# When the weights of expert slots 7 to 9 are asked for, in a decoder layer with 32 experts on one core

### Which function is being tuned?

```python
def hierarchical_moe(h, lp):
    B, T, D = h.shape
    hf = h.reshape(B * T, D)
    lg = (hf @ lp['w_group_router'] + lp['b_group_router']).astype(F32)
    pg = jax.nn.softmax(lg, axis=-1)
    gsel = jnp.argmax(lg, axis=-1)
    ...
    top_v, top_i = lax.top_k(le_sel, TOP_K)
    top_w = jax.nn.softmax(top_v, axis=-1)
    ...
    for gi in range(N_GROUPS):
        hg = jnp.einsum('nd,edf->nef', hf, lp['w_exp_gate'][gi])
        hu = jnp.einsum('nd,edf->nef', hf, lp['w_exp_up'][gi])
        act = jax.nn.silu(hg) * hu * gate[:, gi, :, None].astype(hf.dtype)
        out = out + jnp.einsum('nef,efd->nd', act, lp['w_exp_down'][gi])
    return out.reshape(B, T, D)
```

### Which lines change?

SyncE asks for the weights of slots 7, 8 and 9 together, once the first two gathers have landed (before: slots 7 and 8 after the last transposes of the normed rows, slot 9 after the last router logits). The fillers behind the counts of rows per expert are 4, not 6. VectorE computes the list of experts of further blocks after it has brought the first three halves of transposed rows to SBUF, not before.

```diff
@@ -832,10 +832,11 @@
             sp.wait_ge(s_hn[0], 48)
             sp.wait_ge(s_hn[1], 32)
             sp.wait_ge(full, place[("xT3", 1, 1)] + 1)
-            for i in range(7, 9):
+            done(sp, ("route", 1))
+            for i in range(2):
+                sp.wait_ge(s_gx[i], 16)
+            for i in range(7, 10):
                 load_expert(i, i, s_wgu[i], s_wd[i])
-            done(sp, ("route", 1))
-            load_expert(9, 9, s_wgu[9], s_wd[9])
             sp.wait_ge(s_gx[NXG - 1], 16)
             sp.wait_ge(s_eid, 1)
             load_expert(10, 10, s_wgu[10], s_wd[10])
@@ -1721,7 +1722,7 @@
             mm(o[:, 0:NE], onesm[0:NS], Mk[0:NS, 4, :], False, True)
             close()
             done(pe, ("slots",))
-            kept_busy(bank(("slots",)), 6)
+            kept_busy(bank(("slots",)), 4)
             done(pe, ("counts",))
             bX, bG, bA, bY = [banks[0], banks[7], banks[1]], [banks[2], banks[6]], banks[3], [banks[4], banks[5]]
 
@@ -2679,27 +2680,27 @@
             link(dve.reciprocal(m1, m1))
             link(tt(cw[0], m1, psel, ALU.mult))
             link(tt(cw[1], cw[0], ee, ALU.mult))
+            bX, bG = [banks[0], banks[7], banks[1]], [banks[2], banks[6]]
+
+            def rows_out(n):
+                p, i = n // 2, n % 2
+                dve.wait_ge(s_pX, n + 1)
+                g = gains[:, 3, 4 * i:4 * i + 4].unsqueeze(2).to_broadcast([P, 4, P])
+                tt(xTe[p % 2][:, 4 * i:4 * i + 4, :], bX[n % 3][:, :].rearrange("p (k n) -> p k n", k=4), g, ALU.mult) \
+                    .then_inc(s_vx, 1)
...
+            for n in range(3):
+                rows_out(n)
             link(tt(big, cum.unsqueeze(1).to_broadcast([P, OVER, NE]),
                     iota[:, 0:OVER].unsqueeze(2).to_broadcast([P, OVER, NE]), ALU.is_le))
             link(dve.tensor_reduce(eid[:, 0:OVER], big, X, ALU.add))
             link(ts(eid[:, 0:OVER], eid[:, 0:OVER], float(NE - 1), None, ALU.min))
             link(dve.tensor_copy(eid[:, OVER:OVER + 1], cum[:, NE - 1:NE]))
             dve.tensor_copy(eidI, eid).then_inc(s_eid, 1)
-            bX, bG = [banks[0], banks[7], banks[1]], [banks[2], banks[6]]
...
-            for n in range(3):
-                rows_out(n)
             for b in range(NE):
                 dve.wait_ge(s_as, b + 1)
                 tt(act_e, silu, bG[b % 2][:, BS:2 * BS], ALU.mult).then_inc(s_vm, 1)
```

More of the change, by code:

```diff
@@ L2681, in _ @@
             link(tt(cw[1], cw[0], ee, ALU.mult))
[L2682 to L2687, removed]
             bX, bG = [banks[0], banks[7], banks[1]], [banks[2], banks[6]]
@@ L2702, in _ @@
                 rows_out(n)
+            link(tt(big, cum.unsqueeze(1).to_broadcast([P, OVER, NE]),
+                    iota[:, 0:OVER].unsqueeze(2).to_broadcast([P, OVER, NE]), ALU.is_le))
+            link(dve.tensor_reduce(eid[:, 0:OVER], big, X, ALU.add))
+            link(ts(eid[:, 0:OVER], eid[:, 0:OVER], float(NE - 1), None, ALU.min))
+            link(dve.tensor_copy(eid[:, OVER:OVER + 1], cum[:, NE - 1:NE]))
+            dve.tensor_copy(eidI, eid).then_inc(s_eid, 1)
             for b in range(NE):
```

### Where does the old version spend its time?

One profiled execution on the slowest core, in us unless ns is written; L12 is line 12 of the kernel. 1 busy time (PEld: TensorE's weight loads), 2 busy tenths in 40 slices (PEclk: granted clock), 3 DMA queues, 4 the chain that ended last, 5 costly groups with the idle time before them and its releaser, 6 DMA issues.

```text
span 722.4 us, 15702 instructions
## 1 busy us (share of the span) xinstructions
PE 656.6 (91%) x6712; PEld 487.8 (68%) x6712; DVE 339.0 (47%) x714; ACT 213.0 (29%) x583; POOL 107.9 (15%) x138
## 2 busy tenths in 40 slices
PE   6999999999988989897899999999998999999933
PEld 5874688888877878786755457775545577777711
DVE  3330025994127978874742231447655422222217
ACT  5340212322525344356312011323211022222224
POOL 0040000000064950000000000000000243433210
PEclk9999999999999999997899999999899899999966
DMA  9932405000210010034033803424659899999545
GB/s 274 367 118 72 161 0 175 1 0 1 66 42 34 4 62 5 5 69 173 11 117 74 346 0 117 120 86 142 238 208 393 330 385 408 405 406 403 228 150 225
DMA packets 44698, 115.98 MB, mean 161 GB/s; under 512 B 10339, under 2 KB 14877, under 8 KB 43324
## 3 DMA queue, kind: packets, MB, share of 16 engines
q1 hardware_dynamic: 39172, 104.30, 39.7%
q0 software_dynamic: 4864, 8.53, 3.2%
q10 hardware_dynamic: 592, 2.13, 0.7%
HBM read 107.98 MB, written 16.25 MB: 172 GB/s over the span
## 4 chain that ended last, share of the span: by engine, by line
PE 82%; DVE 8%; ACT 4%; DMA 3%; issue 2%; SPq 0%; POOL 0%; POOLq 0%; DVEq 0%; ACTq 0%
PE bank L986 61%; PE bank L1745 8%; PE bank L990 5%; PE bank L1759 5%; PE bank L1731 3%; DMA arena<-hn_d,arena 1%; PE bank L1753 1%; DVE arena L2431 1%; DVE arena L2399 1%; ACT arena L1940 1%; DMA arena<-in_x_prompt 1%; ACT arena L1960 1%; DVE arena L2286 1%; DMA arena<-pair_d 1%; DVE arena L2313 1%
## 5 line engine op out<-in xcount | busy, mean ns | idle before, releaser
L986 PE MATMUL bank<-arena 64*64 64x64 f32 (+14 forms) x4912 | 490.5, 305 | 39.7 <-DMA arena<-pair_d 10.9
L986 PEld LDWEIGHTS bank<-arena 64*64 64x64 f32 (+4 forms) x4912 | 355.9, 159 | 163.8 <-issue 99.5
L1745 PEld LDWEIGHTS bank<-arena 128*64 128x64 f32 x1024 | 57.0, 135 | 19.5 <-issue 19.4
L941 POOL DMA_INDIRECT arena<-hn_d,arena x16 | 16.7, 1044 | 322.6 <-DVE arena L2658 298.9
L990 PE MATMUL bank<-arena 128*128 128x128 f32 (+4 forms) x392 | 53.0, 285 | 10.5 <-DMA arena<-in_tables 4.8
L1745 PE MATMUL bank<-arena 128*64 128x128 f32 x1024 | 62.0, 272 | 0.0
L990 PEld LDWEIGHTS bank<-arena 128*128 128x128 f32 (+4 forms) x392 | 46.6, 158 | 22.1 <-issue 6.4
L2694 DVE TENSOR_TENSOR arena<-bank,arena 128x512 f32<-128x512 f32 x32 | 22.1, 692 | 54.7 <-PE bank L1731 54.7
L1861 ACT COPY arena<-bank 128x260 f32<-128x260 f32 x40 | 14.8, 376 | 102.7 <-PE bank L986 102.7
L945 POOL DMA_INDIRECT pair_d<-arena x32 | 31.8, 993 | 60.5 <-ACT arena L2100 51.4
L1759 PE MATMUL bank<-arena 128*64 128x512 f32 x128 | 34.5, 618 | 0.9 <-ACT arena L2096 0.9
(11 more groups left out here) (232 smaller groups left out, 537.6 us busy)
## 6 DMA issues: line engine op xcount, KB each, us to landing
arena<-in_w_exp_gate SPq DMA_DIRECT2D x32, 512.0 KB, 10.9
arena<-in_w_exp_up SPq DMA_DIRECT2D x32, 512.0 KB, 12.7
arena<-in_w_exp_down SPq DMA_DIRECT2D x32, 512.0 KB, 13.8
arena<-in_w_in SPq DMA_DIRECT2D x4, 2048.0 KB, 9.0
arena<-in_x_prompt SPq DMA_DIRECT2D x8, 512.0 KB, 5.5
arena<-in_w_out SPq DMA_DIRECT2D x2, 2048.0 KB, 9.2
arena<-in_cache_mem_k SPq DMA_DIRECT2D x8, 512.0 KB, 8.2
arena<-in_cache_mem_v SPq DMA_DIRECT2D x8, 512.0 KB, 4.0
```

The source lines that it names most:

```text
L941: pool.indirect_dma_start(dst, None, hn_d, bass.IndirectOffsetOnAxis(rows.bitcast(U32), 0), bounds_check=NT - 1, oob_is_err=False).then_in ...
L986: last[0] = pe.matmul(out, lhsT, rhs, start=start, stop=stop, skip_group_check=True)
L1745: ins = pe.matmul(o[BS * g:BS * g + BS, 0:2 * BS].rearrange("p (a f) -> p a f", a=2), rows[:, k, :], w[:, 0:2, lo:lo + BS], start=k == 0, ...
```

### How long did it take before?

| | us |
|---|---|
| median of 3 timed runs | 725.14 |
| lowest and highest | 724.25, 728.23 |
| the profiled execution's own time | 724.36 |
| its span in the profile | 722.4 |

### What was expected?

TensorE waits for gathered rows at the head, and saturated DMA makes the last experts wait for late weights. Head gain -2.9, backlog +5.3 and remaining slack -0.9 sum to +1.5 us: 726.7 us, range 721.6 to 731.5.

### Faster or slower?

The kernel now needs 0.61% more time.

| | before | after |
|---|---|---|
| median of 17 timed runs each, side by side, us | 726.10 | 731.22 |
| lowest and highest | 723.91, 735.72 | 725.25, 735.29 |
| ratio, 95% interval | | 1.0061 (1.004 to 1.0083) |
| the profiled execution's own time | 724.36 | 726.72 |
| its span in the profile | 722.4 | 724.9 |

The changed kernel is slower by 0.6%. The medians lie 5.1 us apart; the ratio with its interval, taken over the fast runs of both, makes it 4.4 us (2.9 to 6.0), and the text goes by it. The two profiled executions lie 2.5 us apart. A part of that must be put right first: the profiled execution after came to the expert stage 0.83 us sooner (its first gather starts at 560.64 against 561.47), before anything that the change touches. From the first gather to the end it is 3.3 us longer, inside the interval.

What follows compares the result with a forecast made beforehand.

Steps and rivals of the forecast that it cites:

- The head's gain: Start of the expert stage: without weights in the way, first gate and up products start at about 569.4, 2.9 us earlier.
- The list of expert ids: Start of the expert stage: moving this list's computation is off the path, so no term in the sum.
- The slack at the last expert before: Last expert: up weights landed at 681.2, products started at 685.0, 3.8 us of slack; the earlier start uses 2.9.
- The backlog: DMA from 585 us on: of 9.6 us of work moved behind, 5.3 us stay, since DMA is saturated from there.
- room to take it up: DMA until 585 us: 15.5 us at 113 GB/s under full rate take up 4.3 us of the delayed work.
- The tail after the last weights: After the last experts' weights: the prediction's sum has no term for a change here.
- within half a per cent, a little above: Whole kernel: 726.7 us forecast; within 0.5% of the time before was given chance 0.57.
- the case that the room up to 585 us isn't used: DMA until 585 us: backlog nearer 9.6 us, about 731 us; slower by over 0.5% had chance 0.30.
- The other way: Last experts: backlog stays under the slack, the head's gain stands, 722.3 us; faster by over 0.5% had chance 0.13.

### Why the direction was right and the size too small

The main cause of the measured 0.6% is a debt of DMA work. The weights of slots 7 to 9 (4.7 MB) were asked for at 566.5 us instead of 554.2, 13.1 us later when counted from the first gather (forecast 13.5). From 553 to 569 us the DMA engines moved 151 GB/s instead of 407, and 2.5 MB of that (6.2 us at 406 GB/s) was never made up, because from 585 us until the last weights are issued, near 670, they are full. It shows 70 us later as a wait for up weights at every one of the last eight experts: from the first gate and up products to the last it took 117.8 us instead of 112.7. With 4.2 MB of down weights left out of the changed kernel the same distance was 112.7 us and the kernel took 722.27 us, beside 724.51 for the kernel before; with the late weights alone it took 728.66 us, ratio 1.0062, the whole loss; with only the fillers and the list changed, 724.56 us, ratio 1.0001.

- **The head's gain, forecast as 2.9 us: the mechanism was right, the size 0.4 us too large.** With no weights in their way the gathered rows should come sooner, and the first gate and up products with them. Measured 2.5 us, from 10.85 to 8.36 us between the first gather and the first products. The second gather took 4.3 us (forecast 4.6, before 8.6). The twelve transposes behind it took 1.49 us instead of the 1.75 forecast, but a wait of 0.66 us for VectorE to bring the transposed rows over was missing in the sum. The Trainium skill, "DMA: Bandwidth & Descriptors", section "Queues, rings and completion order", says that each DMA engine takes turns between the queues that have work for it. The trace of the kernel before agrees: the first gather, issued at 561.5 on GpSimd's queue, landed after 7.6 us at 569.1, ahead of two transfers of slot 9 on SyncE's queue that were issued 3 to 4 us before it and landed at 569.9 and 572.0. So the weights slowed the gathers, but did not hold them behind all that was queued.
- **The list of expert ids, forecast to be off the path: right.** In the changed kernel VectorE computes it from 569.4 to 571.4, beside the first gate and up products (569.0 to 572.7). The wait for VectorE before these was 0.66 us with the list moved and 0.59 with it in its old place, and the two edits without the late weights made 1.0001.
- **The slack at the last expert before, forecast as 3.8 us: right.** Its up weights had landed at 681.2 and its products started at 685.0. That they did not wait for bytes shows in the kernel before with 4.2 MB less to load: from the end of its first group of gate and up products to its last group it took 108.99 us, with all bytes 108.97.
- **The backlog, the DMA work still owed where the engines are full again, forecast as 5.3 us: the term that was mis-sized.** Measured 6.2 us by the bytes. The forecast had 9.6 us of work pushed behind the gathers and 4.3 us of room to take it up; it was 10.1 and 3.9. The last up weights landed 5.6 us later in the span, 6.4 us counted from the first gather, so the last products moved by 6.4 - 3.8 = 2.6 us instead of the forecast 5.3 - 3.8 = 1.5.
- **The tail after the last weights, forecast as unchanged: wrong by 0.7 us in the trace.** After the start of the last gate and up products the changed kernel needed 38.1 us, the one before 37.4. The last down products took 1.9 us where they had taken 1.1:

```profile
692.15 1.86 PE L1760 MATMUL bank<-arena 128*64 128x512 f32 x4 [0.31 <-ACT arena L2097]
```

The same products in the kernel before, at full clock:

```profile
690.28 1.08 PE L1759 MATMUL bank<-arena 128*64 128x512 f32 x4 [0.31 <-ACT arena L2096]
```

The mean granted clock from 692 to 694 us was 0.58 in the changed kernel, so most of that stretch ran at the lower level, 1.2 GHz; from 690 to 692 us in the kernel before it was 1.00. Just before, TensorE had the same idle times in both (1.07 and 0.31 us); the changed kernel also had the eight waits for weights before that. The two go together in the traces: with the late weights alone the last down products took 1.90 us as well, and in all four kernels without such waits (the kernel before with and without the 4.2 MB, the changed kernel without them, the fillers and the list alone) they took 1.08 us. That is one traced execution of each, so it is a sign and not a proof. Nor is 0.7 us much beside what this part of the kernel does otherwise: the two kernels with 4.2 MB less to load needed 37.7 and 38.3 us there with the last down products at full clock, as they waited 11.7 and 12.3 us for the scattered results instead of 10.9.

The sum was +1.5 us; the traces give 2.6 + 0.7 = 3.3 us from the first gather on, and the ratio 4.4 us with an interval from 2.9 to 6.0. So the measured time lies at the high side of the forecast: slower by just over half a per cent, where "within half a per cent, a little above" was called likeliest. The last 1.1 us between the traces and the ratio are within the interval, and nothing here assigns them.

The forecast also named about 731 us, for the case that the room up to 585 us isn't used and 9.6 us of backlog stay. That the median came out at 731.22 is luck and doesn't speak for that case: 3.9 us of the room were used, and the 731.22 stand beside 726.10 for the kernel before, not beside the 725.14 that the forecast started from. On that base the ratio gives 729.6. The other way, that the backlog stays under the slack and the head's gain stands (722.3 us), failed, as 6.4 us are more than 3.8.

### What carries over to other kernels?

In these runs a queue that is full from some point nearly to the end worked like a budget: each microsecond it stood idle before that point was paid at the end, less the slack of the last consumer and the room before it filled. So before holding back a prefetch to let a small urgent transfer through, count the bytes held back and look at the last consumer, not at the first: TensorE showed 70 us without any wait between the cause and its effect. And look for a way to let the urgent transfer pass that leaves less idle time (no run here tried one): here the engines moved nothing at all from 557 to 561 us, before the first gather (issued at 560.64) moved its first byte (window of the changed kernel: stretch, its us, busy us of PE, PEld, DVE, ACT and POOL, granted clock, the DMA engines' share and GB/s):

```profile
557.00:561.00 4.00, 4.00 (x27) 3.87 (x28) 1.95 (x7) 0.00 (x0) 0.35 (x1) 0.77 0.00 0
```

### What did the runs show that I had not expected?

Loading 4.2 MB less made the kernel before slower, not equal: 1.0034 (1.001 to 1.0058). One traced execution of it had the clock at the lower level for the first products, 4.70 us instead of 3.71, worth 1 us of some 2.5; another 0.9 us stood behind the loop, where the wait for the scattered results was 12.3 us instead of 10.9. Why, and what the rest is, stays open. And the loss between the last eight experts came in even pieces (4.1 to 4.8 us an expert instead of 3.7) in which no single wait of TensorE in the profile was over 0.9 us, while the whole was 5.1 us.
